# Weight chunks loaded into the low half of their slot and split in place, without landing buffers

### What does this kernel compute?

```python
def adaln(x, g, shift, scale):
    return rmsnorm(x, g) * (1.0 + scale[:, None, :]) + shift[:, None, :]

def peer(h, wq, subkeys, u_tab, v_tab):
    ...
        best, ci = lax.top_k(cand, PEER_TOPK)
        ...
        idx = i1 * N_KEYS + i2
        gsm = jax.nn.softmax(best, axis=-1)
        ue = u_tab[idx]
        act = jax.nn.gelu(jnp.einsum('td,thkd->thk', xb, ue))
        ve = v_tab[idx]
        return jnp.einsum('thk,thkd->td', (gsm * act).astype(ve.dtype), ve)
```

### Which lines change?

The two `raw` buffers are gone. `w_in` and `w_lo` are the same bytes: a chunk is loaded into the low half of its slot, cast to the high half, and the subtraction writes its result over it. The load of a chunk therefore waits until the slot's last use (`made` or `v_done`), which GpSimd waited for before, and the loads are no longer held to two chunks ahead of the splits. Behind the first two, the first loads need no wait; the modulation tiles stand beside other chunks.

```diff
--- before.py
+++ after.py
@@ -11,7 +11,7 @@
 NH = 8
 EPS = 1e-6
 SCALE_B, SCALE_C = 64.0 ** -0.5, 96.0 ** -0.5
-RAW, SPLIT = 2, 8
+SPLIT = 8
 GROUP = 4
 NEG = -1.0e30
 
@@ -88,9 +88,9 @@
         act_at = end[0]
         a_hi = sb("a_hi", [P, KD, T], R)
         a_lo = sb("a_lo", [P, KD, T], R)
-        raw = sb("raw", [P, RAW, 1024])
         w_hi = sb("w_hi", [P, SPLIT, 1024], R)
-        w_lo = sb("w_lo", [P, SPLIT, 1024], R)
+        w_in = sb("w_in", [P, SPLIT, 1024])
+        w_lo = at("w_lo", [P, SPLIT, 1024], end[0] - SPLIT * 4096, R)
         ident = sb("ident", [P, P])
         ones = sb("ones", [P, P])
         iota = sb("iota", [P, P])
@@ -182,8 +182,8 @@
 
         const_in = sem("const_in")
         const1_in, cache_in, cache1_in = sem("const1_in"), sem("cache_in"), sem("cache1_in")
-        raw_in = [sem(f"raw_in{i}") for i in range(RAW)]
-        hi_done, lo_done, slot_free = sem("hi_done"), sem("lo_done"), sem("slot_free")
+        raw_in = [sem(f"raw_in{i}") for i in range(SPLIT)]
+        hi_done, lo_done, slot_ready = sem("hi_done"), sem("lo_done"), sem("slot_ready")
         made = sem("made")
         taken = [sem(f"taken{i}") for i in range(2)]
         mod_in = [sem(f"mod_in{i}") for i in range(8)]
@@ -222,7 +222,7 @@
         BY_DVE = 10
         FIRST_MOD = 16
 
-        MOD_BESIDE = {1: 2, **{n: 3 for n in range(8, 12)}, **{n: 2 for n in range(12, 21)}}
+        MOD_BESIDE = {1: 2, **{n: 3 for n in range(6, 10)}, **{n: 2 for n in range(10, 19)}}
         MOD_BEFORE_ROPE, MOD_BEFORE_CONV = 14, (6, 4, 4, 4)
         EARLY = 5
         BRIDGE = 1
@@ -276,6 +276,16 @@
 
         def has_taken(eng, m):
             eng.wait_ge(taken[m % 2], m // 2 + 1)
+
+        def last_use(n):
+
+            layer, kind, i, size, first, past = CHUNKS[n]
+            if kind == "v":
+                return v_done, 16 * (FIRST_G[layer] + i // GROUP + 1)
+            return made, past
+
+        def landing(slot, size=1024):
+            return w_in[:, slot, 0:size]
 
         def source(n):
             layer, kind, i, size = CHUNKS[n][:4]
@@ -297,11 +307,11 @@
         @block.sync
         def _(sp):
             def load_chunk(n):
-                if n >= RAW:
-                    sp.wait_ge(lo_done, n - RAW + 1)
-                sp.dma_start(raw[:, n % RAW, 0:CHUNKS[n][3]], source(n)).then_inc(raw_in[n % RAW], 16)
-
-            for n in range(RAW):
+                if n >= SPLIT:
+                    sp.wait_ge(*last_use(n - SPLIT))
+                sp.dma_start(landing(n % SPLIT, CHUNKS[n][3]), source(n)).then_inc(raw_in[n % SPLIT], 16)
+
+            for n in range(2):
                 load_chunk(n)
             for n in range(BY_DVE):
                 if n >= 5:
@@ -314,9 +324,9 @@
 
             for l in range(2):
                 tile = FIRST_MOD
-                for n in range(0 if l else RAW - 1, len(CHUNKS)):
+                for n in range(0 if l else 1, len(CHUNKS)):
                     if CHUNKS[n][0] == l and CHUNKS[n][1] not in ("u", "v"):
-                        if l or n >= RAW:
+                        if n >= 2:
                             load_chunk(n)
                         if l == 0:
                             for k in range(tile, tile + MOD_BESIDE.get(n, 0)):
@@ -327,16 +337,16 @@
 
                 with sp.Fori(0, BODIES) as i:
                     for u in range(SPLIT):
-                        n = UC[l] + SPLIT * i + u
-                        sp.wait_ge(lo_done, n - RAW + 1)
-                        sp.dma_start(raw[:, (UC[l] + u) % RAW],
+                        slot = (UC[l] + u) % SPLIT
+                        sp.wait_ge(made, UM[l] - SPLIT + 1 + u + SPLIT * i)
+                        sp.dma_start(landing(slot),
                                      a["u"][l, bass.ds(SPLIT * i + u, 1)].rearrange("o p n -> (o p) n"))\
-                          .then_inc(raw_in[(UC[l] + u) % RAW], 16)
-
-                def load_raw(c, u):
-                    sp.wait_ge(lo_done, VC[l] + c - RAW + 1)
-                    sp.dma_start(raw[:, (VC[l] + u) % RAW], a["v"][l, bass.ds(c, 1)].rearrange("o p n -> (o p) n"))\
-                      .then_inc(raw_in[(VC[l] + u) % RAW], 16)
+                          .then_inc(raw_in[slot], 16)
+
+                def load_values(c, u):
+                    slot = (VC[l] + u) % SPLIT
+                    sp.dma_start(landing(slot), a["v"][l, bass.ds(c, 1)].rearrange("o p n -> (o p) n"))\
+                      .then_inc(raw_in[slot], 16)
 
                 def load_ag(c, u):
                     if not (isinstance(c, int) and c < 4):
@@ -346,7 +356,8 @@
                           .then_inc(ag_in[u % 4], 16)
 
                 for u in range(GROUP):
-                    load_raw(u, u)
+                    sp.wait_ge(*last_use(VC[l] + u - SPLIT))
+                    load_values(u, u)
                 for k in range(2):
                     sp.wait_ge(gates_out[k], 16 * PIECES * 2 * NT * (l + 1))
                 for s in range(2):
@@ -364,7 +376,8 @@
                         sp.dma_start(w_mod_v[:, u], a["w_mod"][1, u]).then_inc(mod_v_in[u], 16)
                 with sp.Fori(1, BODIES) as i:
                     for u in range(SPLIT):
-                        load_raw(u + SPLIT * i, u)
+                        sp.wait_ge(v_done, 16 * (FIRST_G[l] + u // GROUP - 1) + 32 * i)
+                        load_values(u + SPLIT * i, u)
                         load_ag(u + SPLIT * i, u)
                         if l == 0 and u < 3:
                             sp.wait_ge(mod_v_used, u + 1 - 3 + 3 * i)
@@ -379,47 +392,32 @@
 
         @block.gpsimd
         def _(pool):
-            def low(n, slot, rslot, size):
+            def low(n, slot, size):
                 pool.wait_ge(hi_done, n + 1)
-                pool.tensor_tensor(w_lo[:, slot, 0:size], raw[:, rslot, 0:size],
+                pool.tensor_tensor(w_lo[:, slot, 0:size], landing(slot, size),
                                    w_hi[:, slot, 0:size].bitcast(F), ALU.subtract).then_inc(lo_done, 1)
 
-            def last_use(n):
-
-                layer, kind, i, size, first, past = CHUNKS[n]
-                if kind == "v":
-                    return v_done, 16 * (FIRST_G[layer] + i // GROUP + 1)
-                return made, past
-
             def split_chunk(n):
-                slot, rslot, size = n % SPLIT, n % RAW, CHUNKS[n][3]
-                pool.wait_ge(raw_in[rslot], 16 * (n // RAW + 1))
-                if n >= SPLIT:
-                    pool.wait_ge(*last_use(n - SPLIT))
-                pool.tensor_copy(w_hi[:, slot, 0:size], raw[:, rslot, 0:size]).then_inc(hi_done, 1)
-                low(n, slot, rslot, size)
-
-            def split_loop(first, free_sem, free_base, per_body, free_steps, start):
+                slot, size = n % SPLIT, CHUNKS[n][3]
+                pool.wait_ge(raw_in[slot], 16 * (n // SPLIT + 1))
+                pool.tensor_copy(w_hi[:, slot, 0:size], landing(slot, size)).then_inc(hi_done, 1)
+                low(n, slot, size)
+
+            def split_loop(first, start):
                 with pool.Fori(start, BODIES) as i:
                     for u in range(SPLIT):
-                        n0 = first + u
-                        pool.wait_ge(raw_in[n0 % RAW], 16 * (n0 // RAW + 1) + 16 * (SPLIT // RAW) * i)
-                        pool.wait_ge(free_sem, free_base + free_steps[u] + per_body * i)
-
-                        pool.sem_inc(slot_free, 1)
-                        pool.tensor_copy(w_hi[:, n0 % SPLIT, :], raw[:, n0 % RAW, :]).then_inc(hi_done, 1)
-                        low(n0 + SPLIT * i, n0 % SPLIT, n0 % RAW, 1024)
+                        n = first + u
+                        pool.wait_ge(raw_in[n % SPLIT], 16 * (n // SPLIT + 1) + 16 * i)
+                        pool.sem_inc(slot_ready, 1)
+                        pool.tensor_copy(w_hi[:, n % SPLIT, :], landing(n % SPLIT)).then_inc(hi_done, 1)
+                        low(n + SPLIT * i, n % SPLIT, 1024)
 
             for l in range(2):
                 for n in range(len(CHUNKS)):
                     if CHUNKS[n][0] == l and CHUNKS[n][1] not in ("u", "v"):
                         split_chunk(n)
-                split_loop(UC[l], made, UM[l] - SPLIT, SPLIT, [u + 1 for u in range(SPLIT)], 0)
-                for u in range(SPLIT):
-                    split_chunk(VC[l] + u)
-
-                split_loop(VC[l], v_done, 16 * FIRST_G[l], 32,
-                           [16 * (u // GROUP) - 16 for u in range(SPLIT)], 1)
+                split_loop(UC[l], 0)
+                split_loop(VC[l], 0)
 
 
         @block.tensor
```

### What does the profiler show before the change?

The page is one execution under the profiler, slowest core; times in us unless marked ns, Lnnn a source line. Parts: engine busy times, 40 slices in busy tenths (PEclk is TensorE's granted clock), DMA queues, the critical chain, the costliest instruction groups (busy, mean ns, idle before and its releaser), DMA issues.

```text
span 5112.0 us, 94792 instructions
## 1 busy us (share of the span) xinstructions
PE 4885.5 (96%) x34418; PEld 4714.9 (92%) x34418; DVE 3746.7 (73%) x7844; ACT 1033.4 (20%) x1512; POOL 2330.0 (46%) x1206
## 2 busy tenths in 40 slices
PE   7799999999999999999988899999999999999998
PEld 6668999999999999999986689999999999999998
DVE  6962499999994888888733425999999946666665
ACT  2052001332332011010133420012333311111111
POOL 3403455444443555655531134554444436555552
PEclk9879999999999999999998999999999999999999
DMA  5401233677677555555420012336776665454542
GB/s 204 147 11 58 85 122 112 151 165 158 156 165 194 177 185 202 200 186 185 162 64 29 25 62 88 123 111 155 160 166 154 159 165 176 156 181 156 180 157 104
DMA packets 873246, 715.24 MB, mean 140 GB/s; under 512 B 681474, under 2 KB 683234, under 8 KB 872323
## 3 DMA queue, kind: packets, MB, share of 16 engines
q1 hardware_dynamic: 175248, 533.93, 30.6%
q10 hardware_dynamic: 697714, 177.51, 16.6%
HBM read 540.67 MB, written 170.67 MB: 139 GB/s over the span
## 4 chain that ended last, share of the span: by engine, by line
PE 83%; DVE 5%; ACTq 4%; issue 2%; ACT 2%; DMA 2%; SPq 0%; DVEq 0%
PE acc L438 14%; PE acc L440 14%; PE acc L439 14%; PE acc L697 10%; PE acc L698 10%; PE acc L699 10%; PE aux L653 4%; ACTq L954 2%; ACTq L984 2%; DMA ag<-gate_s 1%; PE aux L496 1%; PE aux L603 1%; PE aux L567 1%; PE aux L812 1%; ACT gates L1001 1%
## 5 line engine op out<-in xcount | busy, mean ns | idle before, releaser
L438 PE MATMUL acc<-a_hi,w_hi 128*128 128x320 f32 x5296 | 1673.6, 316 | 49.6 <-DVE a_lo L1180 33.2
L440 PE MATMUL acc<-a_hi,w_lo 128*128 128x320 f32 x5296 | 1640.1, 310 | 0.0
L439 PE MATMUL acc<-a_lo,w_hi 128*128 128x320 f32 x5296 | 1639.9, 310 | 0.0
L384 POOL TENSOR_TENSOR w_lo<-raw,w_hi 128x1024 fp32r<-128x1024 f32 (+1 forms) x601 | 1600.0, 2662 | 48.1
L410 POOL CAST w_hi<-raw 128x1024 fp32r<-128x1024 f32 x496 | 623.7, 1257 | 1863.7 <-PE acc L440 1083.0
L697 PE MATMUL acc<-a_hi,w_hi 128*128 128x320 f32 x4096 | 1276.4, 312 | 33.0 <-DVE a_lo L1421 33.0
L698 PE MATMUL acc<-a_lo,w_hi 128*128 128x320 f32 x4096 | 1269.3, 310 | 0.0
L699 PE MATMUL acc<-a_hi,w_lo 128*128 128x320 f32 x4096 | 1269.2, 310 | 0.0
L438 PEld LDWEIGHTS acc<-a_hi,w_hi 128*128 128x128 f32 x5296 | 999.3, 189 | 55.3 <-issue 37.9
L439 PEld LDWEIGHTS acc<-a_lo,w_hi 128*128 128x128 f32 x5296 | 999.9, 189 | 1.4 <-issue 0.2
L440 PEld LDWEIGHTS acc<-a_hi,w_lo 128*128 128x128 f32 x5296 | 997.7, 188 | 0.0
(11 more groups left out here) (225 smaller groups left out, 3736.9 us busy)
## 6 DMA issues: line engine op xcount, KB each, us to landing
raw<-in_u SPq DMA_DIRECT2D x256, 512.0 KB, 3.6
raw<-in_v SPq DMA_DIRECT2D x256, 512.0 KB, 3.7
gate_s<-gates ACTq DMA_DIRECT2D x80, 1024.0 KB, 13.9
ag<-act_s SPq DMA_DIRECT2D x256, 320.0 KB, 4.0
ag<-gate_s SPq DMA_DIRECT2D x256, 320.0 KB, 4.4
act_s<-a_out ACTq DMA_DIRECT2D x168, 320.0 KB, 2.2
act_s<-tmp ACTq DMA_DIRECT2D x88, 320.0 KB, 2.4
w_mod_v<-in_w_mod SPq DMA_DIRECT2D x48, 512.0 KB, 3.6
```

The lines of the kernel that those rows point to most:

```text
L384: pool.tensor_tensor(w_lo[:, slot, 0:size], raw[:, rslot, 0:size], w_hi[:, slot, 0:size].bitcast(F), ALU.subtract).then_inc(lo_done, 1)
L438: pe.matmul(out, wh, hi[:, k, n], start=(k == 0), stop=False)
L439: pe.matmul(out, wh, lo[:, k, n], start=False, stop=False)
L440: return pe.matmul(out, wl, hi[:, k, n], start=False, stop=(k == kt - 1))
```

### How fast was the old version?

| | before |
|---|---|
| median of 3 runs | 5108.36 us |
| profiled execution | 5114.37 us, span 5112.0 us |
| mean granted TensorE clock | 0.977 of full speed |
| TensorE busy (PE) | 4885.5 us, 96% |
| VectorE busy (DVE) | 3746.7 us, 73% |
| GpSimd busy (POOL) | 2330.0 us, 46% |
| ScalarE busy (ACT) | 1033.4 us, 20% |
| VectorE `x` from `acc`, L1461 | 477.7 us, 1024 times, 477 ns each |
| GpSimd `w_lo`, L384 | 1600.0 us, 601 times, 2662 ns each |

### Faster or slower?

Change in run time: +3.0%.

The changed kernel takes 5267.09 us (median of 4 runs, 5261.64 to 5274.75) against 5113.44 us for the kernel before beside it: 1.0299 times, 95% interval 1.0265 to 1.0334. It is slower by about 154 us.

The account below looks back on a forecast made before the run. The prediction took TensorE, busy 96% of the span, as the bound. A loss of 1.2 us in each of 62 value-loop groups, 75 us (105 us at most), gave 5183 us, range 5108 to 5270.

Parts of the forecast that it names:

- Nothing to gain from deeper prefetch: Value loop: TensorE bounds it and waits for no GpSimd or weight load, so a deeper landing ring removes nothing.
- VectorE stands at the head of each group for `ag`: Value loop: late gate and activation loads delay p_raw before output 0, beyond TensorE's four outputs, 7.0 us.
- The sum: Head of a value-loop group: p_raw ends near 7.9 us, output 0 is taken at 8.7 us, 1.7 us lost.
- GpSimd's subtract holds VectorE's `p_raw` up: Head of a value-loop group: VectorE's two-input operations seem to stand still during the subtract, 4.8 to 7.2 us.
- the discount: Value loop: loss put at 1.2 us a group, 75 us, against 1.7 us and 105 us at most.
- the race: Head of a value-loop group: p_raw against GpSimd's subtract; no loss from this if p_raw wins.
- the 62 counted: Value loops: number of groups taken to lose time at their head, 105 us at most together.
- The landing: Head of a value-loop group: gate rows land 4.2 us after issue, behind two issues of about 0.4 us: 5.0 us.
- the 105 us that the prediction called the most: Value loops: upper loss from the group-head stalls, 62 groups at 1.7 us, more if later subtracts add to it.
- the 75 forecast: Value loops: expected loss in us, 1.2 us a group over 62 groups; slower was given 0.78.
- The modulation tiles moved to earlier chunks: First 400 us: tiles loaded two chunks earlier take some waits; with p_raw inside the four outputs, about 5100 us; faster 0.08.

### Why was the prediction right in its side and wrong in its size?

The main cause of the slowdown is that the loads of the activations and gates (`ag`) start later, because they stand in SyncE's order behind value chunks that now wait for their slot. With that wait alone put into the kernel before, landing buffers kept, the kernel took 5266.37 us, against 5267.09 us for the whole change and 5115 us without. With the `ag` loads alone moved ahead of the wait in the changed kernel it took 5138.15 us. The prediction named this path. What held of it:

- Nothing to gain from deeper prefetch: right. TensorE never waited for GpSimd's splits in the value loops before. After, it doesn't either, though each chunk is loaded only when its slot is free. In-place splitting costs nothing that the profile shows (2647 against 2662 ns a subtract).
- VectorE stands at the head of each group for `ag`, and TensorE runs out of its four outputs: right for layer 1. The sum said 1.7 us of stall a group. In layer 1 of the profile there are 30 such stalls, 51.9 us, 1.73 us each.
- GpSimd's subtract holds VectorE's `p_raw` up: the trace agrees, `p_raw` took 1.86 us and ended 0.68 us after the subtract; with the `ag` loads issued ahead of the value chunk it ran before the subtract and took 0.83 us. The takes of `x` read PSUM and keep their 0.34 us beside a subtract, and matmuls run on. The Trainium skill, "SBUF — State Buffer", section "SBUF: two separate sides", states it as a rule: VectorE and GpSimd share a pair of ports, and an operation of VectorE with two inputs in SBUF waits for the whole of a GpSimd instruction that reads SBUF and holds them. By that rule the trace's order, subtract first, is the bad one.

Two terms were wrong, and one came out by luck:

- The failed step is the discount. The prediction worked out 1.7 us a group and then took 1.2, since `p_raw` might win the race against the subtract; that took some 30 us off. By its own times the race was lost: the subtract was to begin at 4.8 us and the gates to land at 5.0. In a group of layer 1 (from 4824.4 us) the subtract began 4.96 us after the group's start and the gates landed at 6.2 us. All 30 groups of layer 1 whose `ag` loads had moved stalled (30 a layer, 60 in place of the 62 counted). The landing was taken from the kernel before as 4.2 us, where chunks are issued 4 us apart; after the change four chunks with their `ag` are issued in one burst of 6.7 us, and for the first chunk of that group, the one that counts, it was 5.06 us. Behind it the landings grow (median of all gate halves in layer 1's loop 7.5 us), but that is not what costs: with the wait alone put into the kernel before, that median was 4.7 us and the loop as long (993.2 against 993.0 us).
- There was no term for the clock. Idle time grew by 113.6 us in the two loops, near the 105 us that the prediction called the most; but another 42.4 us are busy time for the same matmuls, the larger part of it at the lower clock that followed 17 of the stalled groups. So the 160.9 us between the two profiled spans are the 75 forecast, 30 of the discount, 9 of further idle time, 42 of busy time and 5 outside the two loops.
- Layer 0 was counted like layer 1. It lost as much (79 and 77 us), but in part by another path that the prediction had no term for, so that the agreement of its 105 us with the idle time is in part luck. Of 54.7 us of waits for `x` in layer 0's loop 33.9 fall at output 4 (counted from 0), where the four outputs in hand run out, and 20.8 at output 11, in every second group. VectorE takes output 7 behind a reduction of a modulation tile, and this reduction with its copy takes 6.8 us on average there, 4.7 before; in the timeline it runs beside GpSimd's splits, which now come some 4 us later in a group (in layer 1 the first cast starts 3.8 us after the group's start, 0.1 before). Repairs of the head alone point to it: putting the `ag` first within each chunk, or taking two outputs before the first `p_raw`, left at most 0.3 us of waits at output 4 in either layer and brought layer 1 from 993 back to 918 us, but layer 0 only from 1018.1 to 1020.6 and 1007.9 us, with more waits at output 11 in their place (43.9 and 36.5 us). No run moves the splits or the reductions alone, so this second cause is read from the timeline and not shown by an experiment.

The modulation tiles moved to earlier chunks gained nothing: the first value loop began at 1632.9 us after, 1627.3 before, and anywhere from 1619.0 to 1628.5 us in the other runs. What is left in the kernel with early `ag` loads, about 23 us by the medians, wasn't isolated; in its profiled execution, 14.2 us longer than the one before, 15.0 us are in layer 0's loop.

### What carries over to other kernels?

A queue that issues in order ties every load behind a wait to that wait. Before a load is moved behind a later event, list what stands behind it in the same queue, and when each of those is used; here the weights were needed a whole group (28 us) after their issue could start, and the two small loads behind them within some 5 us (7.0 us of outputs in hand, less 1.6 for forming `p_raw` and taking an output). On the reader's side, an operation on freshly loaded data should not stand ahead of the operations that release another engine's buffers: two outputs taken first were enough for a whole layer. Two loops of the same form are to be counted apart when one of them has other work on the engine that is late. And a stall that repeats should be priced at more than its length, as the clock may fall after it.

### What did the runs show of the hardware?

The granted clock fell after single stalls of under 2 us. Layer 1 of the changed kernel, TensorE's busy time (matmuls started), granted clock, share of the transfer engines and GB/s, in stretches of 2.5 us around the stall of one group:

```profile
4734.00:4736.50 2.50, 2.50 (x20) 1.00 0.96 288
4736.50:4739.00 2.50, 0.73 (x5) 1.00 1.02 396
4739.00:4741.50 2.50, 2.47 (x13) 0.75 1.03 413
4741.50:4744.00 2.50, 2.50 (x12) 0.57 1.02 401
4744.00:4746.50 2.50, 2.50 (x19) 1.00 0.18 67
```

After 1.80 us without work TensorE resumed at 4739.03, and from 4740.61 on, for some 3 us, the clock was at its lower level (1.2 of 2.4 GHz) and matmuls took 0.47 us in place of 0.31. That group took 31.7 us from cast to cast (4734.20 to 4765.86). Another group of the same loop stalled 1.74 us, kept a clock of 1.00, and took 29.9 us (4828.24 to 4858.14), against 28.16 us before. So nearly equal stalls may or may not cost 1.8 us more: in layer 1 the slow matmuls followed 10 of the 30 stalls, those of 1.75 to 2.29 us, and not the other 20, of 1.47 to 1.84 us. With the wait alone in the kernel before they followed 7 of 30 stalls, of 1.83 to 2.16 us, in layer 1 and did not follow one of 2.52 us, so the length of the stall alone doesn't decide. The Trainium skill, "TensorE: Matmul & The Clock Gate", section "HAM oscillation — how this bites in real kernels", tells of a kernel that falls back to the lower clock at each wait for a transfer, of some 3 to 5 us; no stall in these groups was as long, and the clock fell after some of them.

The burst itself was fast: 396 to 413 GB/s with the transfer engines fully busy. Single loads in it still took up to twice as long to land: the gate halves of the first to the fourth chunk of a burst 5.0, 7.0, 8.0 and 9.1 us (medians of layer 1's loop), 4.2 us before, when chunks were issued 4 us apart. That each stood behind those issued before it fits this order and isn't shown otherwise. A loop can thus move the same bytes at a higher momentary rate and have each of them later.
